# The first columns of a combined projection in two groups instead of three

**Profile.** One profiled execution on the slowest core, in us unless ns is written; L12 is line 12 of the kernel. 1 busy time (PEld: TensorE's weight loads), 2 busy tenths in 40 slices (PEclk: granted clock), 3 DMA queues, 4 the chain that ended last, 5 costly groups with the idle time before them and its releaser, 6 DMA issues.

```text
span 753.9 us, 11315 instructions
## 1 busy us (share of the span) xinstructions
PE 743.6 (99%) x4194; PEld 640.1 (85%) x4194; DVE 507.0 (67%) x678; ACT 414.6 (55%) x779; POOL 156.6 (21%) x262
## 2 busy tenths in 40 slices
PE   8999999999999999999999999999999999999996
PEld 7999887888798888888889998788888988888885
DVE  5878777567765656656686887866668565565664
ACT  6866675434664544444576866744447454454452
POOL 1980432000130111110128414210003110011110
PEclk9999999999999999999999999999999999999999
DMA  7866633565455555456349584345363646655511
GB/s 259 214 201 216 216 113 114 177 210 168 136 200 193 197 174 198 153 199 210 104 114 247 181 280 137 112 136 184 128 223 134 213 158 221 197 193 177 203 66 56
DMA packets 79501, 132.19 MB, mean 175 GB/s; under 512 B 15290, under 2 KB 21476, under 8 KB 79204
## 3 DMA queue, kind: packets, MB, share of 16 engines
q1 hardware_dynamic: 79188, 131.64, 53.1%
q10 hardware_dynamic: 272, 0.00, 0.0%
HBM read 130.59 MB, written 1.05 MB: 175 GB/s over the span
## 4 chain that ended last, share of the span: by engine, by line
PE 95%; DVE 3%; ACT 1%; issue 0%; POOL 0%; POOLq 0%; ACTq 0%; DVEq 0%
PE acc L1377 16%; PE acc L1379 16%; PE acc L1378 16%; PE tp L1696 6%; PE sc L1696 6%; PE acc L1411 4%; PE sc L1513 4%; PE tp L1352 3%; PE tp L1698 3%; PE sc L1698 3%; PE sc L1454 2%; PE sc L1453 2%; PE sc L1452 2%; PE sc L1377 2%; PE sc L1378 1%; PE sc L1379 1%
## 5 line engine op out<-in xcount | busy, mean ns | idle before, releaser
L1016 DVE TENSOR_TENSOR w_lo<-raw,w_hi 128x1024 fp32r<-128x1024 f32 (+4 forms) x256 | 307.4, 1221 | 167.3 <-ACT w_hi L675 165.6
L675 ACT CAST w_hi<-raw 128x1024 fp32r<-128x1024 f32 (+4 forms) x256 | 251.6, 997 | 182.9 <-PE acc L1379 94.7
L1377 PE MATMUL acc<-w_hi,s_hi 128*128 128x512 f32 x288 | 112.6, 391 | 0.0
L1379 PE MATMUL acc<-w_hi,s_lo 128*128 128x512 f32 x288 | 112.3, 390 | 0.0
L1378 PE MATMUL acc<-w_lo,s_hi 128*128 128x512 f32 x288 | 112.1, 389 | 0.0
L1377 PE MATMUL acc<-w_hi,s_both 128*128 128x512 f32 (+2 forms) x256 | 95.6, 373 | 0.0
L1379 PE MATMUL acc<-w_hi,s_both 128*128 128x512 f32 (+2 forms) x256 | 93.4, 365 | 0.0
L1378 PE MATMUL acc<-w_lo,s_both 128*128 128x512 f32 (+2 forms) x256 | 93.3, 365 | 0.0
L528 POOL TENSOR_TENSOR tok<-relu_h 128x512 f32<-128x512 f32 x32 | 37.0, 1160 | 266.0 <-ACT relu_h L781 244.7
L1696 PE MATMUL tp<-s_both,w_hi 128*128 128x512 f32 x192 | 70.0, 398 | 0.0
L1696 PE MATMUL sc<-s_both,w_hi 128*128 128x512 f32 x192 | 69.9, 398 | 0.0
(11 more groups left out here) (212 smaller groups left out, 1325.0 us busy)
## 6 DMA issues: line engine op xcount, KB each, us to landing
raw<-in_w_mlp_in SPq DMA_DIRECT2D x32, 1024.0 KB, 5.4
raw<-in_w_mlp_out SPq DMA_DIRECT2D x32, 1024.0 KB, 5.0
raw<-in_w_in SPq DMA_DIRECT2D x24, 1024.0 KB, 5.4
raw<-in_w_oa SPq DMA_DIRECT2D x8, 1024.0 KB, 5.0
raw<-in_w_out SPq DMA_DIRECT2D x8, 1024.0 KB, 5.0
raw<-in_w_ob SPq DMA_DIRECT2D x4, 1024.0 KB, 5.0
raw<-in_w_in SPq DMA_DIRECT2D x3, 768.0 KB, 4.8
raw<-in_w_in SPq DMA_DIRECT2D x4, 576.0 KB, 6.4
```

Source lines behind the costliest of these rows:

```text
L675: s.copy(high, src).then_inc(hi_ready, 1)
L1016: v.tensor_tensor(low, src, high, ALU.subtract).then_inc(lo_ready, 1)
L1377: mm(banks[t][:, 0:N], h[:, kk, tk], wh[:, k, :], start=(start and k == 0), stop=False)
L1379: ins = mm(banks[t][:, 0:N], low[:, kk, tk], wh[:, k, :], start=False, stop=(stop and k == b - a - 1))
```

**Old kernel.**

| what | before |
|---|---|
| time, median of 3 runs | 755.87 us (755.72 to 756.13) |
| profiled execution, its own time | 755.86 us |
| its span | 753.9 us |
| PE busy | 743.6 us (99%), 4194 instructions |
| DVE busy | 507.0 us (67%) |
| ACT busy | 414.6 us (55%) |
| POOL busy | 156.6 us (21%) |
| DMA | 132.19 MB, mean 175 GB/s |
| PE in the chain that ended last | 95% |
| all waits of PE in the trace | 2.7 + 0.6 + 0.4 + 0.2 us |

**Reference program.**

```python
IN_SPLITS = (1024, 128, 128, 384, 256 + 32, 1024, 1024)   # A.q A.k A.v | c_q | c_kv, k_rope | gates
u = rms_norm(x, g_mix_pre)
proj = u @ w_in
qa, ka, va, cq, ckv, ga, gb = jnp.split(proj, IN_OFFSETS, axis=-1)
qa = apply_rope(qa, ...); ka = apply_rope(ka, ...)        # branch A: windowed attention with sinks
y_a = swa_sink_attention(qa, ka, va, sinks)
cq = rms_norm(cq, q_norm)                                 # branch B: latent attention
qb = cq @ w_uq                                            # per head: 64 without, 32 with rotary
c_kv, k_pe = split(ckv, [256])
c_kv = rms_norm(c_kv, kv_norm)
kv = c_kv @ w_ukv
k_pe = apply_rope(k_pe, ...)
y_b = mla_attention(qb, kb, vb)
...
```

**Change tried.** The columns of w_in are contiguous in the order q (1024), keys and values (256), latent q (384), latent kv with rotary key (288). The first 928 columns to be multiplied are cut anew: the last 128 columns of latent q go with latent kv and the rotary key (416 columns), and then keys and values go with the first 256 columns of latent q (512 columns, in four loads of 256 rows). Latent kv is scaled and turned first. Latent q is scaled after the scaled angles and the rotary key, and is turned in the middle of the q product instead of ahead of it. The PSUM pairs of the q product and of the products behind it change places.

```diff
-    [("cq", 4, BQL)] * 2 + [("ckv", 4, BKL + BR)] * 2 + [("kv", 4, 2 * AKV * AD)] * 2
+    [("cq2", 4, C_GATE - C_CQ2)] * 2 + [("kvcq", 2, C_CQ2 - C_KV)] * 4
...
-    out += [("cq", 0), ("cq", 1), ("angles",), ("ckv",), ("kA",), ("kpe",), ("qpe",)]
+    out += [("ckv",), ("cq", 0), ("cq", 1), ("angles",), ("kA",), ("kpe",), ("qpe",)]
...
# sync: loads
+                for h in range(2):
+                    if l > 0 or h > 0:
+                        load(pos, n, w[h * COL:(h + 1) * COL, C_CQ2:C_GATE])
...
+                for q in range(4):
+                    load(pos, n, w[2 * q * P:2 * (q + 1) * P, C_KV:C_CQ2])
...
# GpSimd
-                for name, c0, N in (("cq", 0, BQL), ("ckv", BQL, BKL)):
+                def scale_latents(name, c0, N):
...
+                scale_latents("ckv", L_CKV, BKL)
                 if l == 0:
-                    pool.wait_ge(rstd_ready, 3 * TT)
+                    pool.wait_ge(rstd_ready, 2 * TT)
                     tables()
...
+                for t in range(TT):
+                    pool.wait_ge(latent_out, pos.count(2 * TT, t + 1))
+                    kp = latent[:, t, L_PE:L_PE + BR]
+                    pool_rope(kp.rearrange("p (h c d) -> p h c d", h=1, c=2), 1, BR // 2, t, 2).then_inc(pool_roped, 1)
...
+                scale_latents("cq", 0, BQL)
                 for t in range(TT):
                     pool.wait_ge(proj_out, pos.count(10, 2 * PROJ["kv"] + t + 1))
...
# TensorE
-                for i, p in enumerate(range(4, 8)):
-                    product(pos, p, 4 * (i // 2), s1, pair[1], i == 0, i == 3)
-                    if l == 0 and i == 0:
+                for i, p in enumerate(range(4, 12)):
+                    product(pos, p, 2 * (i // 2), s1, pair[1], i == 0, i == 7)
+                    if l == 0 and i == 4:
                         turn_rest()
...
-                for i, p in enumerate(range(8, 12)):
-                    product(pos, p, 4 * (i // 2), s1, pair[0], i == 0, i == 3, free=latent_free(0) if i == 0 else None)
-                for t in range(TT):
-                    pe.wait_ge(latent_scaled, pos.count(2 * TT, t + 1))
-                    turn(pos, ("cq", t), [latent[:, t, k * P:(k + 1) * P] for k in range(KQ)])
-                turned_product(pos, 12, pair[1], free=latent_free(1))
+                pe.wait_ge(latent_scaled, pos.count(2 * TT, TT))
+                turn(pos, ("ckv",), [latent[:, t, L_CKV + k * P:L_CKV + (k + 1) * P] for t in range(TT) for k in range(KV)])
+
+                def turn_latent_q():
+                    for t in range(TT):
+                        pe.wait_ge(latent_scaled, pos.count(2 * TT, TT + t + 1))
+                        turn(pos, ("cq", t), [latent[:, t, k * P:(k + 1) * P] for k in range(KQ)])
+
+                turned_product(pos, 12, pair[0], free=latent_free(0), between=turn_latent_q)
                 pe.wait_ge(angle_rows, pos.count(1, 1))
...
-                pe.wait_ge(latent_scaled, pos.count(2 * TT, 2 * TT))
-                turn(pos, ("ckv",), [latent[:, t, BQL + k * P:BQL + (k + 1) * P] for t in range(TT) for k in range(KV)])
+                turned(pos, ("cq", 1))
```

More of the change, by code:

```diff
@@ L48 @@
 KQ, KV = BQL // P, BKL // P
+L_PE, L_CKV, L_CQ2 = BQL + BKL, BQL, 2 * P
 C_Q, C_KV, C_CQ = 0, AH * AD, AH * AD + 2 * AKV * AD
 C_CKV = C_CQ + BQL
+C_CQ2 = C_CQ + 2 * P
 C_GATE = C_CKV + BKL + BR
@@ L78, in transfers, with parts @@
 def transfers(n):
-    upto = sum(KQ if LOADS[m][0] in ("uqp", "uqn") else 1 for m in range(n % RAW, n + 1, RAW))
-    return upto, sum(KQ if LOADS[m][0] in ("uqp", "uqn") else 1 for m in range(n % RAW, NL, RAW))
+    def parts(m):
+        return {"uqp": KQ, "uqn": KQ}.get(LOADS[m][0], 1)
+    return sum(parts(m) for m in range(n % RAW, n + 1, RAW)), sum(parts(m) for m in range(n % RAW, NL, RAW))
 def piece_rows(p):
@@ L128 @@
 PROJ = {n: i for i, n in enumerate(("kv", "uqp", "uqn", "ukv0", "ukv1"))}
-POOL_ROPED = {n: i for i, n in enumerate(("kA", "kpe", "qB"))}
+POOL_ROPED = {n: i for i, n in enumerate(("kpe", "kA", "qB"))}
 GATED = {n: i for i, n in enumerate(("g0", "g1", "g2", "g3", "oa0", "ob0", "oa1", "ob1"))}
-SUMS = {n: i for i, n in enumerate((s, t) for s in ("x", "cq", "ckv", "mixpost", "xm", "mlppost") for t in range(TT))}
+SUMS = {n: i for i, n in enumerate((s, t) for s in ("x", "ckv", "cq", "mixpost", "xm", "mlppost") for t in range(TT))}
 NSUM = len(SUMS)
@@ L383, in _ @@
             for k0, k1 in (piece_rows(0), piece_rows(1)):
-                sp.dma_start(raw[:, 0, k0 * BQL:k1 * BQL].rearrange("p (k n) -> p k n", k=k1 - k0),
-                             w_in[0][k0 * P:k1 * P, C_CQ:C_CQ + BQL].rearrange("(k p) n -> p k n", p=P))\
+                N = LOADS[0][2]
+                sp.dma_start(raw[:, 0, k0 * N:k1 * N].rearrange("p (k n) -> p k n", k=k1 - k0),
+                             w_in[0][k0 * P:k1 * P, C_CQ2:C_GATE].rearrange("(k p) n -> p k n", p=P))\
                     .then_inc(first_loaded if k0 == 0 else raw_full[0], 16)
@@ L404, in _ @@
                 n = 0
-                for c0, N in ((C_CQ, BQL), (C_CKV, BKL + BR), (C_KV, 2 * AKV * AD), (0, COL), (COL, COL)):
+                for h in range(2):
+                    if l > 0 or h > 0:
+                        load(pos, n, w[h * COL:(h + 1) * COL, C_CQ2:C_GATE])
+                    if l == 0 and h == 1:
+                        sp.dma_start(x[:, 1, :], x_d[0, P:2 * P, :]).then_inc(x_loaded[1], 16)
+                    n += 1
+                for q in range(4):
+                    load(pos, n, w[2 * q * P:2 * (q + 1) * P, C_KV:C_CQ2])
+                    if l == 0 and q == 1:
+                        for src, (c, k) in list(zip((g_mix_pre, g_mlp_pre, q_norm, kv_norm), GAINS))[1:]:
+                            sp.dma_start(gain_rest[DEPTH * (c - KD):DEPTH * (c - KD + k), :],
+                                         src.rearrange("l (k p) -> (l k) p", p=P)).then_inc(rest_loaded, 16)
+                    n += 1
+                for c0, N in ((0, COL), (COL, COL)):
                     if n == 8:
@@ L420, in _ @@
                             sp.dma_start(sink_in[:, :], sinks_d[l].partition_broadcast(P)).then_inc(sinks_loaded, 16)
[L421 to L428, removed]
+                        load(pos, n, w[h * COL:(h + 1) * COL, c0:c0 + N], wait=n != 6)
                         n += 1
@@ L601, in _ @@
                 for t in range(TT):
+                    pool.wait_ge(latent_out, pos.count(2 * TT, t + 1))
+                    kp = latent[:, t, L_PE:L_PE + BR]
+                    pool_rope(kp.rearrange("p (h c d) -> p h c d", h=1, c=2), 1, BR // 2, t, 2).then_inc(pool_roped, 1)
+                    pool.wait_ge(pool_roped, pos.count(6, 2 * POOL_ROPED["kpe"] + t + 1))
+                scale_latents("cq", 0, BQL)
+                for t in range(TT):
                     pool.wait_ge(proj_out, pos.count(10, 2 * PROJ["kv"] + t + 1))
@@ L606, in _ @@
                     g.tensor_scalar(halves[:, :, 1, 1], halves[:, :, 0, 0], -1.0, None, ALU.mult).then_inc(pool_roped, 1)
-                    pool.wait_ge(pool_roped, pos.count(6, t + 1))
-                for t in range(TT):
[L610 to L613, removed]
+                    pool.wait_ge(pool_roped, pos.count(6, 2 * POOL_ROPED["kA"] + t + 1))
                 for t in range(TT):
@@ L817, in _ @@
                 hi(pos, 6)
+                if l == 0:
+                    take_sines()
+                hi(pos, 8)
                 for t in range(TT):
                     act.wait_ge(latent_out, pos.count(2 * TT, t + 1))
[L820 to L824, removed]
+                    sum_squares(("ckv", t), 0, latent[:, t, L_CKV:L_CKV + BKL]).then_inc(sums_ready, 1)
+                hi(pos, 14)
                 for t in range(TT):
                     act.wait_ge(latent_out, pos.count(2 * TT, TT + t + 1))
-                    sum_squares(("ckv", t), 0, latent[:, t, BQL:BQL + BKL]).then_inc(sums_ready, 1)
-                hi(pos, 14)
-                used(pos, 11)
+                    sum_squares(("cq", t), 0, latent[:, t, 0:BQL]).then_inc(sums_ready, 1)
+                hi(pos, 15)
+                act.wait_ge(rest_now, 1)
+                turned_hi(pos, ("ckv",))
                 for t in range(TT):
-                    v = acc[t][:, AKV * AD:2 * AKV * AD].rearrange("p (g d) -> p g d", g=AKV)
+                    v = acc[2 + t][:, AKV * AD:2 * AKV * AD].rearrange("p (g d) -> p g d", g=AKV)
                     early, late = slice(0, CHUNK), slice(CHUNK, P)
@@ L840, in _ @@
                         s.activation(v_ends[late, 1], v[early], ACT.Copy, scale=rs(("x", t))[early])
-                    s.activation(k_a[:, t, :, 0:AD], acc[t][:, 0:AKV * AD].rearrange("p (g d) -> p g d", g=AKV), ACT.Copy,
+                    s.activation(k_a[:, t, :, 0:AD], acc[2 + t][:, 0:AKV * AD].rearrange("p (g d) -> p g d", g=AKV), ACT.Copy,
                                  scale=rs(("x", t))).then_inc(proj_out, 1)
-                act.wait_ge(rest_now, 1)
+                hi(pos, 16)
```

(45 more changed lines are left out.)

**After the run.** Run time went up by 0.63%.

The changed kernel takes 761.23 us (median of 5 executions, 759.30 to 761.78); the kernel before, run again beside it, 755.90 us. The ratio is 1.0063 (95% interval 1.0052 to 1.0074): 5.3 us slower. The profiled execution took 761.23 us, with a span of 759.3 us.

A forecast was written before the change was run, and what follows sets the result against it. The prediction took TensorE to bound the kernel (743.6 us busy in a span of 753.9) and summed 755.9 - 1.4 + 4 + 0.2 to about 758.7 us. It predicted 758.6 us, range 755.8 to 760.6.

The forecast's parts named there:

- TensorE bounds the head of the layer: Between 30 and 75 us, the rewritten stretch, TensorE never idles; any new wait adds to the end in full.
- GpSimd would be late in layer 0: Middle of layer 0's q product: latent q wanted at 37.5 us, scaled at 39.5 to 43; TensorE waits 2 to 5, likeliest 4.
- Its consumer: TensorE's transposes of latent q in layer 0, after half of the q product: forecast to want latent q at 37.5 us.
- layer 1 would lose 0 to 0.5 us: Layer 1, without constants: latent q arrives about when TensorE wants it, a wait of 0 to 0.5 us.
- regrouping saves 1.4 us in two layers: First 928 columns of w_in in two groups instead of three: gain 0.6 to 0.9 us a layer, 1.4 in all.
- the forecast 11.1: Layer 0, second column group: forty-eight 512-column matmuls, about 10.9 us, plus 0.2 for the transpose of the gains: 11.1 us.
- the sum, saving against wait and nothing else: Whole kernel: 755.9 less 1.4 saved, plus 4 for layer 0's wait and 0.2 for layer 1's, about 758.7 us.
- The strongest alternative that the prediction named: Layer 0: GpSimd unstretched, latent q by 38 us, saving nearly whole, 755.0 us; chance of faster given as 0.08.

**Why the prediction was right on the wait and too low on the time.**

The main cause of the measured outcome: in layer 0 GpSimd's list, in program order, puts constants (8.4 us) and the rotary key (2.0 us) ahead of latent q, which the change makes the last latent to be finished and the one that TensorE wants half a product later. TensorE stood idle for 3.84 us, waiting for latents, and then ran 3.2 us at half clock. With the constants and the rotary key both moved behind latent q in the changed kernel, these waits vanished and it took 755.11 us, against 761.23 us for the change as it stands and 755.97 us for the kernel before.

- That TensorE bounds the head of the layer, so that a wait reaches the end in full: right. It was 6.09 us behind on entering layer 1 and still 5.35 us at its last matmul; the difference is layer 1's own saving.
- That GpSimd would be late in layer 0 with constants, tables, angles and rotary key, and TensorE wait 2 to 5 us for latent q, likeliest 4: right, 3.11 us of idle time (2.87 and 0.24). Latent q was forecast scaled at about 42 and was at 43.2. Its consumer too came later than forecast, 39.5 instead of 37.5. One wait was put at nothing: the constants made latent kv late as well, scaled at 33.2 us, and TensorE stood idle for 0.73 us ahead of it. That the three together come to 3.84, so near the 4 forecast for latent q alone, is luck.
- That layer 1 would lose 0 to 0.5 us: there was no wait. Its GpSimd has no constants and finished latent q at 413.8 us, just as TensorE came for it (413.73).
- That regrouping saves 1.4 us in two layers: too much. With all waits for latents removed the gain was 0.86 us. Layer 1 gave 0.8; layer 0 gave 0.1 (first x transposes of layer 1 at 376.54 us with the waits removed, 376.65 before). In layer 0 the second group of columns took 12.0 us instead of the forecast 11.1. Of this, 0.65 us is a new wait for a split weight piece at 25 us (0.39 by the idle time), where ScalarE now makes the sines, two table loads with them, from 20.46 to 23.6 us, between the casts of two pieces that TensorE is about to use. That the sines cause this wait is read from the trace; no run moved them.
- The step that failed is the sum, saving against wait and nothing else: it let TensorE go on at full speed after idling. The granted clock fell from 1.00 to 0.50, that is from 2.4 to 1.2 GHz, some 1.8 us after the end of the idle 2.9 us, and 15 matmuls of 256 columns took 3.2 us instead of 1.8. With useless matmuls filling 1.7 us of the wait, the clock stayed at 1.00 and the kernel took 759.42 us, 1.8 us less, though the latent came as late as ever. The Trainium skill, "TensorE: Matmul & The Clock Gate", Part 1 (the HAM clock gate), says that an idle array falls to the lower clock. The trace agrees, 0.50 after the wait. The fall differs from one execution to the next: those of the changed kernel ran from 759.30 us, at a mean granted clock of 0.998, to 761.78 us, at 0.995.

The sum as it should have stood: 755.9, less 0.9, plus 4.4 for the three waits, plus 1.5 for the clock, 760.9 us, within the spread of the executions (759.30 to 761.78, median 761.23). The 4.4 us are the waits from start to start of TensorE's matmuls, which overlap; the idle time in the profile, 3.84 us, begins only at the end of the last matmul and leaves 0.6 us out.

The strongest alternative that the prediction named, GpSimd running unstretched so that latent q comes by 38 us, did not occur as the change stands, but its time of 755.0 us is nearly that of the kernel in which the list was reordered, where latent q came at 38.4.

**What to carry to other kernels.**

When a change makes another value the last one ready, walk through the whole list of the engine that finishes it, in program order: an engine that is busy 21% of the span can be full just there, and what stands ahead in its list matters more than its own step. Price a wait of TensorE in a kernel that it bounds with more than its length: here 2.9 us of idleness brought a fall of the clock that cost some 1.5 us more, and the idle time itself understated the wait, because matmuls overlap. A moved item that costs nothing before a change (755.77 against 755.93 us with the constants moved in the kernel before) can be worth 3.6 us after it.

**What the runs showed of the hardware that was not expected.**

- The clock fell after short idleness. With the constants moved alone, waits of 1.05 and 0.69 us, 0.55 us of transposes between them, were followed by a clock of 0.50 in the profile, and the executions lie in two groups 1.3 us apart; with the rotary key moved alone, waits of 0.51 and 0.68 us were followed by 1.00 in the profile, and ten executions lie within 0.5 us. With useless matmuls ahead of the wait, 1.29 and 0.24 us of idleness were followed by 1.00.
- Half clock did not double a matmul's time. Matmuls of 256 columns started 0.12 us apart at 1.00 and 0.21 us at 0.50.
- Small GpSimd operations that started beside it were held for as long as a VectorE subtraction of two tensors in SBUF ran: a 128x32 product of 0.25 us took 1.24 us, from 33.45 to 34.69, beside a subtraction that ended at 34.57. Of the 84 rotary-key steps in the traces of before, after and the five experiments, 16 started while such a subtraction ran, and each of them ended 0.11 to 0.12 us after it; the other 68 took 0.25 to 0.26 us. The Trainium skill, "GPSIMD Engine Reference", section 1 (Specifications), says that the two engines share their SBUF interfaces and contend where a VectorE instruction has two SBUF inputs; the trace agrees.
